# Attention output norm: the sums of squares are spread by one product with ones, and GpSimd takes the inverse root of 512 columns

## What was changed

The squares are multiplied by a full matrix of ones, with heads side by side on 512 columns, so that every partition gets the sum of each head and token. VectorE scales all 512 columns and adds EPS, GpSimd takes the power -0.5 of 512 columns instead of 4, and VectorE multiplies the output by them from SBUF. The diagonal matrices and the product that spread them over the partitions are gone. The power of the convolution's layer norm stays as it was.

```diff
-        s_tasks = [t for t in tasks if t[0] in ("kdm", "lv", "diag", "kd", "ss", "bc")]
+        s_tasks = [t for t in tasks if t[0] in ("kdm", "lv", "diag", "kd", "ss")]
...
# TensorE
             def attend(t):
                 kind, c = t[0], t[1]
-                if kind in ("kdm", "lv", "diag", "kd", "ss", "bc"):
+                if kind == "bc":
+                    return
+                if kind in ("kdm", "lv", "diag", "kd", "ss"):
...
                 elif kind == "ss":
                     pe.wait_ge(sem("o_sq"), c + 1)
 
-                    for j in range(8):
-                        m = pe.matmul(PS[:, bank, j // 2:j // 2 + 1], o_sq[:, j, :], ones[:, 0:1], start=(j % 2 == 0), stop=(j % 2 == 1))
-                elif kind == "bc":
-                    pe.wait_ge(sem("o_diag"), c + 1)
-                    m = pe.matmul(PS[:, bank, :], ones, view(RST, 512), start=True, stop=True)
+                    squares_of = o_sq.rearrange("p (h b) t -> p b h t", b=2)
+                    for j in range(2):
+                        m = pe.matmul(PS[:, bank, :], ones, squares_of[:, j], start=(j == 0), stop=(j == 1))
...
# GpSimd
                     if t[0] == "ss":
-                        rsqrt(rs[:, 0:H], "score_taken", s_tasks.index(t) + 1, "o_rstd")
+                        rsqrt(view(RST, 512), "score_taken", s_tasks.index(t) + 1, "o_rstd")
...
# VectorE
+                if kind == "bc":
+                    dve.wait_ge(sem("o_rstd"), c + 1)
+                    o4 = o_t.rearrange("p (h b) t -> p h b t", h=H)
+                    r4 = view(RST, 512).rearrange("p (h o t) -> p h o t", h=H, o=1).broadcast_to([P, H, 2, P])
+                    link(dve.tensor_tensor(o4, o4, r4, ALU.mult))
+                    g = prm[:, PB + R_GLA:PB + R_GLA + 8].rearrange("p (k o) -> p k o", o=1).to_broadcast([P, 8, P])
+                    link(dve.tensor_tensor(o_t, o_t, g, ALU.mult))
+                    gt = GT[:, :, P * c:P * c + P]
+                    dve.wait_ge(sem("ga_ready"), 8)
+                    link(dve.tensor_tensor(gt, gt, o_t, ALU.mult))
...
                     elif kind == "ss":
-                        dve.tensor_scalar(rs[:, 0:H], PS[:, 4 + s % 2, 0:H], 1.0 / DV, EPS, ALU.mult, ALU.add).then_inc(sem("score_taken"), 1)
-                        diagonals("o_rstd", c + 1, "o_diag")
-                    elif kind == "bc":
...
+                        dve.tensor_scalar(view(RST, 512), PS[:, 4 + s % 2, :], 1.0 / DV, EPS, ALU.mult, ALU.add).then_inc(sem("score_taken"), 1)
```

More of the change, by code:

```diff
@@ L1275, in take @@
                 kind, c = t[0], t[1]
-                if kind in ("kdm", "lv", "diag", "kd", "ss", "bc"):
+                if kind == "bc":
[8 more added lines that the diff above has]
+                    link(dve.tensor_tensor(gt, gt, o_t, ALU.mult))
+                    if c == NT - 1:
+                        dve.nop().then_inc(sem("attention_done"), 1)
+                    return
+                if kind in ("kdm", "lv", "diag", "kd", "ss"):
                     s = n_s[0]
```

## What the kernel has to compute

```python
o = gla_chunked(q * DK ** -0.5, k, v, log_a)              # (B, H=4, L, DV=256)
o = o * lax.rsqrt(jnp.mean(o * o, axis=-1, keepdims=True) + EPS)
o = o.transpose(0, 2, 1, 3).reshape(B, L, V_W) * gla_norm_g[i]
branch_a = o * jax.nn.silu(og)
...
h = h + (g_a * branch_a + g_b * branch_b) @ w_out[i]
...
y = hier_moe(rmsnorm(h, norm2_g[i]), ...)                 # 64 experts, 2 of them for each token
```

## The kernel as it stood

| | before |
|---|---|
| median of three runs | 1681.23 us |
| profiled execution, its own time | 1681.16 us |
| its span | 1679.4 us |
| PE busy | 1416.7 us (84%) |
| DVE busy | 511.4 us (30%) |
| POOL (GpSimd) busy | 311.7 us (19%) |
| chain that ended last | DMA 46%, PE 40%, DVE 9%, POOL 3% |

### Its profile

The page is one execution under the profiler, slowest core; times in us unless marked ns, Lnnn a source line. Parts: engine busy times, 40 slices in busy tenths (PEclk is TensorE's granted clock), DMA queues, the critical chain, the costliest instruction groups (busy, mean ns, idle before and its releaser), DMA issues.

```text
span 1679.4 us, 18053 instructions
## 1 busy us (share of the span) xinstructions
PE 1416.7 (84%) x7779; PEld 812.9 (48%) x7779; DVE 511.4 (30%) x861; ACT 165.9 (10%) x296; POOL 311.7 (19%) x259
## 2 busy tenths in 40 slices
PE   6999999999989997699988788878777887777781
PEld 5887534455555444455544444444444444444440
DVE  3589991536543213511111111011011111110113
ACT  1002302211110000000000000000000000000001
POOL 1488302343431000011101000000001010010000
PEclk8999999999999999699999999999999999999996
DMA  6121121111110744499999999999999999999963
GB/s 208 51 101 51 51 91 59 50 51 51 51 51 24 298 175 161 185 425 423 424 425 425 425 425 424 425 425 426 424 425 424 425 426 424 425 425 425 425 278 154
DMA packets 67903, 464.30 MB, mean 276 GB/s; under 512 B 14965, under 2 KB 23465, under 8 KB 43247
## 3 DMA queue, kind: packets, MB, share of 16 engines
q1 hardware_dynamic: 57519, 452.61, 65.4%
q0 software_dynamic: 10304, 10.53, 1.8%
HBM read 467.27 MB, written 20.97 MB: 291 GB/s over the span
## 4 chain that ended last, share of the span: by engine, by line
DMA 46%; PE 40%; DVE 9%; POOL 3%; issue 1%; SPq 0%; ACT 0%; POOLq 0%; DVEq 0%
DMA arena<-w_ed 19%; DMA arena<-w_eg 14%; PE PS L565 12%; DMA arena<-w_eu 11%; PE PS L738 7%; PE PS L521 5%; DVE arena L1213 5%; PE PS L753 3%; PE PS L680 3%; POOL arena L1026 2%; PE PS L578 2%; PE PS L614 2%; DMA arena<-hn_rows,idx_pair 0%; PE PS L647 0%; PE PS L641 0%
## 5 line engine op out<-in xcount | busy, mean ns | idle before, releaser
L738 PE MATMUL PS<-arena 128*64 128x256 f32 x4096 | 498.8, 394 | 103.0 <-DMA arena<-w_eg 82.4
L738 PEld LDWEIGHTS PS<-arena 128*64 128x64 f32 x4096 | 303.8, 136 | 300.4 <-issue 134.6
L753 PE MATMUL PS<-arena 128*64 128x512 f32 x1024 | 233.3, 596 | 64.6 <-DMA arena<-w_ed 64.6
L565 PE MATMUL PS<-arena 128*128 128x512 f32 x576 | 254.8, 599 | 0.7 <-ACT arena L857 0.7
L1554 DVE COPY arena<-PS 128x256 f32<-128x256 f32 x64 | 27.1, 424 | 558.3 <-PE PS L747 558.3
L1100 POOL DMA_INDIRECT y_rows<-arena,to_rows x64 | 63.9, 998 | 707.0 <-ACT arena L959 683.8
L565 PEld LDWEIGHTS PS<-arena 128*128 128x128 f32 x576 | 109.3, 193 | 132.0 <-issue 130.9
L753 PEld LDWEIGHTS PS<-arena 128*64 128x64 f32 x1024 | 79.6, 136 | 190.5 <-issue 187.8
L1213 DVE SCALAR_TENSOR_TENSOR arena<-arena 128x512 f32<-128x512 f32 x240 | 168.9, 778 | 0.0
L521 PE MATMUL PS<-arena 128*128 128x264 f32 (+1 forms) x672 | 155.0, 395 | 0.4 <-DVE arena L1188 0.4
L521 PEld LDWEIGHTS PS<-arena 128*128 128x128 f32 (+1 forms) x672 | 127.5, 190 | 27.6 <-issue 0.8
(11 more groups left out here) (193 smaller groups left out, 820.1 us busy)
## 6 DMA issues: line engine op xcount, KB each, us to landing
arena<-w_eg SPq DMA_DIRECT2D x64, 2048.0 KB, 47.5
arena<-w_eu SPq DMA_DIRECT2D x64, 2048.0 KB, 46.8
arena<-w_ed SPq DMA_DIRECT2D x64, 2048.0 KB, 47.0
arena<-w_in SPq DMA_DIRECT2D x10, 2048.0 KB, 7.9
arena<-w_in SPq DMA_DIRECT2D x8, 1024.0 KB, 10.7
arena<-w_pw SPq DMA_DIRECT2D x2, 2048.0 KB, 8.7
arena<-w_out SPq DMA_DIRECT2D x2, 2048.0 KB, 17.6
arena<-y_rows SPq DMA_DIRECT2D x8, 512.0 KB, 7.4
```

The source lines that it names most:

```text
L565: t = pe.matmul(PS[:, b, :], w[:, k, P * c:P * c + P], moving[:, k, 0:T], start=(k == 0), stop=(k == KT - 1))
L738: t = pe.matmul(PS[CAP * g:CAP * g + CAP, bank, 256 * a:256 * a + 256], xv[:, k, col0:col0 + CAP], w[:, k, g], start=(k == 0), stop=(k == ...
L753: t = pe.matmul(PS[CAP * g:CAP * g + CAP, 6 + e, :], hT[e][:, j % 2, j // 2, :], w[:, j, 512 * g:512 * g + 512], start=(j == 0), stop=(j = ...
```

## On the chip

Slower: a run takes 18.0% more time than it did.

The changed kernel takes 1979.1 us (median of four runs, 1976.62 to 1999.77), the kernel before 1682.99 us beside it (1678.52 to 1704.82). The ratio is 1.1797, with a 95% interval of 1.1695 to 1.1899; it leaves out the run of 1704.82 us, which counts as a slow one, so it is not the quotient of the two medians. The profiled execution took 1976.62 us, its span is 1974.9 us, 295.5 us more than before.

A forecast was written before the change was run, and what follows sets the result against it. TensorE was taken to set the time around the change, with expert weights then arriving at a fixed rate. 73 + 73 + 76 + 51 - 4, plus some 15 us for a slow clock, gave about +284 us: 1965 us, range 1885 to 2015.

The forecast's parts named there:

- upper bound of 0.25: GpSimd's power: a column of four, charged with the op's start, costs 0.25 us at most.
- 77 us: GpSimd's power of 512 columns: estimated as 1.0 + 508 x 0.15 = 77 us, four times.
- the other way named: GpSimd's power works through columns in a pipeline: 512 cost under 3 us, time about 1678 us; no separate chance given.
- clock term: After TensorE's pauses: some 15 us added for a slow clock.
- TensorE would stop at the level products: After each of the first three powers, TensorE stops because GpSimd makes the level operands in order behind the power.
- 73 + 73 + 76 us: First three powers: the whole 76 us counts in chunk 3; a 6.87 us projection hides some in the other two, 73 each.
- 51 us: Behind the last power: TensorE runs four of eight next projections (27.5 us) until four banks are full; about 51 us count.
- a later attention moves the whole stream of weights by as much: Experts from 704 us: weights arrive at a fixed 424 GB/s, so an attention stage ending later delays the stream equally.
- Its 4 us for the spreading products and the diagonals: Attention chain: removing all four spreading products and the diagonals saves 4 us.

## Review

### Why the prediction was right

**Main cause.** GpSimd's power of 512 columns takes 81.93 us, four times, where one of 4 columns took 1.02 us. The traces are compared from the first state product of the attention to the first turn of gathered rows of the experts. With the changed kernel's power cut to 4 columns and all else kept, this stretch is 4.0 us shorter than before the change instead of 297.5 us longer. With a power of half the columns 162.2 us of it come back. With a plain product in the place of the wide power the instruction takes 1.04 us and the stretch is 8.0 us shorter than before the change. The rest of the change costs nothing that the runs show.

**The price of the power.** The prediction took it from two small forms, 608 ns for one column and 1019 ns for four. Their slope is 0.137 us a column, which would give 71 us for 512 columns. The prediction took 0.15 instead, between this and an upper bound of 0.25, and so 77 us; no row gave the 0.15, and that it lies so near is in part luck. Between 256 and 512 columns (41.13 and 81.93 us) it measured 0.159 us. What was right with a reason is that the price goes by the column, and the other way named, 512 columns in a pipeline for under 3 us, is refuted. The 77 us are 5 us short for each of the four, 20 us, of which a clock term that was too large gave 8 back; the forecast of 1965 us stands against 1979.1 us measured. The Trainium skill (GPSIMD Engine Reference, section 3.1) gives about 2.6 cycles an element for an addition of two inputs on this engine. At the 1.2 GHz of the working there that is an estimate of 1.1 us for 512 columns. The trace agrees for a product of 512 columns, with 1.04 us; the power on the same columns took 79 times that.

**Who pays.** The prediction said that TensorE would stop at the level products, because GpSimd makes their operands in order behind the power. The trace shows three pauses of up to 84.3 us there, 239.2 us in all. With the wide power put alone into the old kernel, its result unused, TensorE waited 240.4 us in the same three places. So in these three places the position in GpSimd's queue is the cause, and the need for the inverse root isn't.

**How much is hidden.** The prediction counted 73 + 73 + 76 us for the first three. From the end of the product for the sums to the next level product behind it, the trace has 84.4, 84.3 and 84.2 us, where before it had 7.0, 7.0 and 3.3 us: 77.4, 77.3 and 81.0 us. Each term is some 4 to 5 us above the prediction, by the price of the power. One projection of 6.87 us does run beside each of the first two, as forecast. It ran there before the change too, so it hides 3.6 us of the added time (81.0 against 77.4) and not its whole length; the prediction's 73 instead of 76 allows for that.

**The last chunk.** The prediction let TensorE run four of the next eight projections beside the last power, until the four banks are full, and counted 51 us. The trace has the four projections (26.84 us busy between 769 and 856 us) and then a wait of 60.2 us for VectorE, which frees the banks only behind the norm, and the norm needs the inverse root. From the end of the last product for the sums to the end of the eight projections it is 117.5 us instead of 59.7: 57.8 us. The term was 7 us low: 5 by the power, 2 by a slow clock.

**The clock.** The prediction set 15 us for a slow clock after the pauses, for which it had no row; this term was too large. The granted clock was 0.51 of full speed in the third pause (651 to 734 us), when TensorE did nothing, so near 1.2 GHz of the 2.4. The first sixteen records of level products behind the first two pauses took 3.75 and 3.55 us on the chain instead of 1.78, the projection behind the first one 8.14 us instead of 6.87, and the last four projections 29.82 us instead of 27.5. The third place had 3.57 us before the change too. In all that is some 7 us. The router has another 2.6 us of it: two groups of its products (L689 and L699) took 1.97 and 3.68 us instead of 1.09 and 1.99, at a granted clock of 0.72 instead of 1.00 where they begin. That isn't shown to come from the pauses, since the kernel with a power of 4 columns has 1.71 and 3.67 us there without them.

**What moves with it.** The prediction said that a later attention moves the whole stream of weights by as much. From the first turn of gathered rows to the end it is 988.5 us before and 989.1 us after. The ten buffers of weights did not absorb the delay: loads after the tenth wait for the experts to use a buffer, and the experts start behind the router. The waits of the weight loads for the experts' products (L738) are the same, 532.3 us in 122 times before and 532.9 us after.

**The sum.** 77.4 + 77.3 + 81.0 + 57.8 = 293.5 us, and 5 us of slow clock behind the first two pauses, less 3 us for spreading products that are gone from the chain, is 295.5 us. From the first state product to the end of the eight projections the traces have 295.3 us more. Up to the first turn of gathered rows another 2.2 us come in, most of it in the router: 297.5 us. The attention started 2.6 us earlier and the experts took 0.6 us longer, which gives the 295.5 us between the two spans. The prediction's 284 us came from four powers that were each 5 us too short and a clock term that was 8 us too long. Its 4 us for the spreading products and the diagonals were low: with a plain product in the place of the power, the changed kernel's stretch is 8.0 us shorter than before.

### What to carry to other kernels

Price an operation by its function, not only by its shape: on the same 512 columns GpSimd took 1.04 us for a product and 81.9 us for a power. Where a value is the same in every partition or in every column, take the inverse root of the few distinct numbers and spread them afterwards; the product with ones that looked like overhead cost about 1 us on the chain in each of the first three chunks and, with the diagonals, 4.7 us behind the last one (measured with a plain product in the place of the power), and the power that replaced them takes 82 us. And before a long instruction is put into the queue of an engine that works in order, look at what that engine makes next and who waits for it, even if the long instruction's own result is not urgent.

### What the runs showed that was not expected

The kernel has two kinds of start, and the change in the attention doesn't decide which. In the traces of before and after, GpSimd's four decay sums (L1032) took 1.6 us each and the attention started at 319.0 and 316.4 us; in the four traces of the experiments two of them took 34.9 and 36.9 us and the attention started at 338.3 to 340.7 us. The first of them in the timeline of GpSimd in the kernel before:

```profile
162.28 1.61 POOL L1032 TENSOR_TENSOR arena<-arena 128x528 f32<-128x528 f32 x1 [4.12 <-ACT arena L876]
```

And in the kernel with a power of 4 columns, where two instructions are joined in one row:

```profile
161.23 36.15 POOL L1032 TENSOR_TENSOR arena<-arena 128x528 f32<-128x528 f32 x2 [4.12 <-ACT arena L876]
201.72 38.12 POOL L1032 TENSOR_TENSOR arena<-arena 128x528 f32<-128x528 f32 x2 [4.33 <-ACT arena L876]
```

VectorE is busy there without a gap with the convolution in both, 39.00 of 39.00 us between 161 and 200 us, and both engines read two operands from SBUF. Where GpSimd's sums took 1.6 us, the sixty convolution instructions around them (L1213) took 49.47 us; where one of the sums took some 35 us, they took 41.89. So either GpSimd waits or VectorE is slowed. In every trace one product on L1026 takes 36.1 us in the same way. The Trainium skill (SBUF — State Buffer, section "SBUF: two separate sides") says that VectorE with two SBUF inputs and GpSimd take a shared pair of ports as an exclusive lock. The 36 us of an instruction that otherwise takes 1.6 agree with a lock that isn't granted between VectorE's back-to-back instructions. But no run here took the convolution away to show it, and what lets GpSimd through in one execution and not in another stays open. It would fit that one chip gave 1680.22 us and, in twelve of 13 runs, 1701.58 to 1707.13 us for the same kernel, but no trace of those runs shows it.

The price of the wide power was the same on two kinds of data: 81.92 to 81.96 us in the changed kernel on mean squares, and 81.93 us on the squares in the scratch buffer. It was also the same whether other engines worked beside it, as at the first power, or none did, as at the third.
